# Blocks of two 64-row parts, each of its own expert, as column tiles in the routed-expert loop of an encoder layer

## The chip, the cores and the metric

One core of one Trainium2 chip runs the whole program in one launch. The metric is the device time of that launch in microseconds (us). The kernel before has a median of 2883.7 us over three runs (2883.22 to 2883.85). 

## The reference

One encoder layer runs over two sequences of 1024 tokens, 1024 features each, in float32. Its first half is attention beside a gated linear recurrence. Its second half is a mixture of experts, and the change lies there:

```python
def swiglu(x, w_in, w_out):
    g, up = jnp.split(x @ w_in, 2, axis=-1)
    return (jax.nn.silu(g) * up) @ w_out

def moe(u, p):
    ...
    _, idx = lax.top_k(jnp.where(expert_mask, choice, -jnp.inf), TOP_K)
    w = jnp.take_along_axis(scores, idx, axis=1)
    w = w / jnp.sum(w, axis=-1, keepdims=True) * ROUTED_SCALE
    routed = routed_experts(xt, idx, w, p['w_exp_in'], p['w_exp_out'])
    shared = swiglu(xt, p['w_sh_in'], p['w_sh_out'])
    return (routed + shared).reshape(B, S, D)
```

`routed_experts` sums, for each token, the results of its 6 experts out of 64, each weighted. An expert has a first weight of 1024 x 512 (2 MB) and a second of 256 x 1024 (1 MB). The 2048 tokens give 12288 rows of work. The reference's routing of these inputs is uneven: an expert has between 24 and 620 rows.

## The kernel before

The program runs in stages: `front` (modulation, projections, recurrence), `attention`, `mixing` (output projection, norms, shared expert, router, and the tables of the routing), then `experts`, then `output` (last norm). The change is in `experts`, in the tables that `mixing` makes for it, and in a few waits of `output`.

**Blocks.** `mixing` writes each expert's list of (token, weight) to DRAM as it ranks the tiles. Its `tables()` (from line 1814) rounds each expert's count up to blocks of 128 rows, sums these, and writes two rows of numbers to DRAM: `count_d` (the block after an expert's last, and the number of blocks) and `block_d` (the expert of each block). The loop has a number of turns read from `count_d`, and each turn does two blocks. It rounds up to whole pairs.

**What a block is.** TensorE does `first` (line 1252): eight k-slices of x (128 x 128, stationary) against the expert's first weight (512 columns, moving) into `pH`. ScalarE takes silu of one half of it (line 1141), VectorE multiplies by the other (`gate`, line 1181), TensorE transposes the result, 2 tiles (`gated`, line 1250), ScalarE copies these out (line 1151). `second` (line 1280) multiplies by the second weight into `pY` (named mx_pU in the trace), four matmuls of 512 columns. VectorE scales by the gate and the routing weight into `y` (`result`, lines 1199 and 1204). GpSimd adds `y` to the accumulator rows in DRAM.

**The order on TensorE** is a software pipeline: `first` of block b+1, with `gated` of block b in its middle, then `second` of block b.

**GpSimd's queue** is `add` (line 1113). For block b it copies the row numbers (`ex_sidx`, line 1114) and those of the gather of block b+4 (line 1090), waits for `y`, issues the scatter with addition (line 1120), issues four gathers of 128 x 256 for block b+4 (line 1096), and then waits until the scatter has landed and frees the buffer of `y`:

```python
            pool.wait_ge(y_ready, b + 2)
            ...
            nc.gpsimd.indirect_dma_start(acc_d, ..., y[:, u, :], None,
                                         compute_op=ALU.add).then_inc(scattered, 16)
            if more:
                gather(b + 4, u)
            if not last:

                pool.wait_ge(scattered, b * 16 + 16)
                pool.sem_inc(y_free, 1)
```

There are two buffers of `y` and two of gathered rows. VectorE turns the gathered rows (line 1177) into x, transposed, before it gates the block ahead of them.

**SyncE's queue** loads expert weights into a ring of four places. The load of expert e+4 waits for the last `second` of expert e, by a count that SyncE reads from `count_d` with `value_load` (line 1075). The tables are in DRAM, so each `value_load` is two register loads on the engine's own sequencer, TENSOR_LOAD in the trace: first the table's address, then the number. TensorE's queue reads the expert of each block in the same way (line 1239).

Of the kernel before, what the change touches and what calls it, by code (L numbers as in the profile page):

```python
# [19 lines left out]
P = 128  # L20
# [22 lines left out]
TOP_K = 6  # L43
# [5 lines left out]
RING = 4  # L49
CUMS = RING + 1 + N_EXP  # L50
# [968 lines left out]
def experts(nc, ctx, u2_d, acc_d, count_d, block_d, left, weights, cst, places_left, banks, signals, apart):  # L1019
# [7 lines left out]
    wi, wo, g2, xg, raw, gidx, w_in, gathered, raw_in = left  # L1027
# [4 lines left out]
    tables_out, z_stored, z_ready = signals  # L1032
    sem = lambda n: ctx.enter_context(nc.semaphore("ex_" + n))
    sidx = ctx.enter_context(nc.sbuf_tensor("ex_sidx", [P, 2], I32))
# [4 lines left out]
    G, tokf = piece(wsi, 8, 4), piece(wsi, 12).rearrange("p (c t) -> p c t", c=2)  # L1039
    tok, wgt, second = piece(wsi, 13).bitcast(I32), piece(wsi, 14), piece(wsi, 15)  # L1040
    y = piece(wso, 8, 8).rearrange("p (u d) -> p u d", u=2)
    spread = piece(wso, 0, 4).rearrange("p (c g a j) -> p c g a j", c=2, g=4, a=4)
    quarter = piece(wso, 4, 4).bitcast(I32).rearrange("p (b g) -> p b g", g=4)
    u2_q = u2_d.rearrange("t (a f) -> (t a) f", a=4)
# [5 lines left out]
    w_ready, gate_ready = sem("w_ready"), sem("gate_ready")  # L1050
    x_turned, h_mm, silu_ready, h_ready, g_mm, g_copied, y_mm, y_ready = (
        sem("x_turned"), sem("h_mm"), sem("silu_ready"), sem("h_ready"), sem("g_mm"), sem("g_copied"), sem("y_mm"), sem("y_ready"))
    MAXB = N_EXP + T * TOP_K // P

    def pairs(eng):


        return eng.value_load(count_d[:, CUMS:CUMS + 1], min_val=N_EXP - 3, max_val=MAXB) // 2

    def sync_part(sp):  # L1060
        sp.sem_inc(w_in[RING - 1], 32)
        def load(r, src_in, src_out):
            sp.dma_start(wi[:, r, :, :], src_in).then_inc(w_in[r], 16)
            sp.dma_start(wo[:, r, :, :], src_out).then_inc(w_in[r], 16)


        for r in range(RING):
            if r:
                load(r, w_exp_in[r].rearrange("(k p) f -> p k f", p=P), w_exp_out[r].rearrange("(c p) d -> p c d", p=P))
                sp.wait_ge(w_in[r - 1], 32)  # L1070
            sp.sem_inc(w_ready, 1)
        with sp.Fori(1, N_EXP // RING) as q:
            for r in range(RING):

                done = sp.value_load(count_d[:, bass.ds(q * RING + (r + 1), 1)], min_val=0, max_val=MAXB)
                sp.wait_ge(y_mm, done + 1)
                load(r, w_exp_in[bass.ds(q * RING + r, 1)].rearrange("a (k p) f -> p (a k) f", p=P),
                     w_exp_out[bass.ds(q * RING + r, 1)].rearrange("a (c p) d -> p (a c) d", p=P))

                sp.wait_ge(w_in[(r - 1) % RING], q * 32 + 32)  # L1080
                sp.sem_inc(w_ready, 1)
        sp.wait_ge(w_in[RING - 1], (N_EXP // RING + 1) * 32)
        sp.sem_inc(w_ready, 1)

    def gpsimd_part(pool):
# [17 lines left out]
        pool.wait_ge(quarter_ready, 2)  # L1103
# [32 lines left out]
    def scalar_part(act):  # L1136
# [5 lines left out]

        act.wait_ge(entries_mm, 1)
        nc.scalar.activation(wgt, pA[:, 1, 0:2 * P], ACT.Copy).then_inc(entries_ready, 1)
        silu(0)
        act.wait_ge(tables_out, 32)
        n = pairs(act)

# [11 lines left out]
        silu(last + 1)  # L1160
        gated_rows(last + 1)

    def vector_places(dve):
        dve.wait_ge(raw_in, 32)
# [965 lines left out]
```

## Time and profile before

| | |
|---|---|
| median of 3 runs | 2883.7 us |
| span of the profiled execution, first to last instruction | 2881.8 us |
| TensorE matmul busy | 2738.3 us (95%) |
| VectorE busy | 1581.8 us (55%) |
| GpSimd busy | 1076.2 us (37%) |
| ScalarE busy | 691.3 us (24%) |
| mean granted TensorE clock | 0.981 |
| matmuls of `first`, line 1263 | 937.2 us in 2080 |
| matmuls of `second`, line 1280 | 467.6 us in 1040 |
| scatters, line 1120 | 212.2 us in 130 |

The profiled execution has no separate time beside its span; the span is 1.9 us under the median of the runs. A float32 matmul shows as two records, so a block has 16 records of line 1263 and 8 of line 1280, and 130 blocks were run. The busy time of a matmul group is the union of its records. Busy time on GpSimd counts the issuing of indirect transfers, not their flight. A wait of an engine's sequencer that falls while the engine still works at what was queued before costs nothing.

### The profile page before, as it was taken

The page shows a single profiled execution, that of the slowest core. Times are in us where ns is not written, and L with a number is a line of the kernel's source. Part 1 is how long each engine was busy: PE and PEld are TensorE (multiplying, and loading weights), DVE is VectorE, ACT ScalarE, POOL GpSimd, SP SyncE. Part 2 cuts the span into 40 slices and gives each one's busy share as a digit, 9 for nine tenths or more (in the row PEclk, how much of TensorE's full clock was granted, in tenths as well). Part 3 has the DMA queues.
Part 4 walks back from the last instruction along what each step waited for, and adds up shares of the span by engine and source line. Part 5 has one row for each costly group of instructions (what it writes and reads, how often), then busy time and mean ns, then how long its engine had stood idle before and what let it go on. Part 6 is the DMA issues. An engine that isn't in the chain of part 4 may idle for free.

```text
span 2881.8 us, 31407 instructions
## 1 busy us (share of the span) xinstructions
PE 2738.3 (95%) x9145; PEld 1334.1 (46%) x9145; DVE 1581.8 (55%) x2551; ACT 691.3 (24%) x1204; POOL 1076.2 (37%) x1128
## 2 busy tenths in 40 slices
PE   7999999899999999899899999999999999999992
PEld 2345444455555455455444444444444444444440
DVE  4477356778877577778733344334343343333336
ACT  2354354366666311111100000000000000000004
POOL 2002001100000123233456656566565666556654
PEclk9999999899999999999899999999999999999996
DMA  9531010310000311311288798986978688899847
GB/s 350 182 115 55 19 33 8 128 44 12 12 12 8 136 59 59 109 60 59 76 268 233 229 324 228 315 253 166 285 220 264 183 248 248 257 306 287 244 96 255
DMA packets 189138, 464.37 MB, mean 161 GB/s; under 512 B 22524, under 2 KB 47294, under 8 KB 187646
## 3 DMA queue, kind: packets, MB, share of 16 engines
q1 hardware_dynamic: 138142, 311.89, 30.3%
q0 software_dynamic: 50912, 151.41, 21.3%
q8 instruction: 47, 0.77, 0.1%
q14 instruction: 37, 0.30, 0.0%
HBM read 359.28 MB, written 99.75 MB: 159 GB/s over the span
## 4 chain that ended last, share of the span: by engine, by line
PE 58%; DVE 4%; DMA 2%; issue 1%; POOL 1%; ACT 0%; DVEq 0%; SPq 0%; POOLq 0%
PE mx_pH L1263 30%; PE mx_pU L1280 15%; PE mx_pA L1901 3%; PE mx_pL L1901 3%; PE mx_pU L1963 2%; PE mx_pH L1926 2%; PE mx_pB L1934 1%; DMA s_acc<-mx_wso,ex_sidx 1%; PE mx_pB L1250 1%; DVE ring L1397 1%; DMA kT<-s_u,ex_gidx 1%; PE mx_pA L1938 0%; PE mx_pU L1911 0%; DVE mx_st L1723 0%; DMA ring<-s_acc 0%
## 5 line engine op out<-in xcount | busy, mean ns | idle before, releaser
L1263 PE MATMUL mx_pH<-ring,mx_wsi 128*128 (+1 forms) x2080 | 937.2, 593 | 6.4 <-DVE mx_h L1181 3.4
L1096 POOL DMA_INDIRECT kT<-s_u,ex_gidx x516 | 570.4, 1105 | 158.9 <-issue 153.5
L1263 PEld LDWEIGHTS mx_pH<-ring,mx_wsi 128*128 128x128 f32 x2080 | 385.4, 190 | 443.7 <-issue 443.7
L1280 PE MATMUL mx_pU<-qT,mx_hT 128*128 x1040 | 467.6, 592 | 1.5 <-DVE mx_wso L1204 1.5
L1177 DVE STREAM_TRANSPOSE mx_wsi<-kT 128x1024 f32<-128x1024 f32 x130 | 161.6, 1243 | 350.4 <-DMA kT<-s_u,ex_gidx 350.3
L1280 PEld LDWEIGHTS mx_pU<-qT,mx_hT 128*128 128x128 f32 x1040 | 197.5, 190 | 250.0 <-issue 250.0
L1120 POOL DMA_INDIRECT s_acc<-mx_wso,ex_sidx x130 | 212.2, 1632 | 189.5 <-DVE mx_wso L1204 126.7
L1204 DVE SCALAR_TENSOR_TENSOR mx_wso<-mx_pU,mx_wsi 128x1024 f32<-128x1024 f32 x130 | 166.9, 1284 | 186.5 <-PE mx_pU L1280 182.7
L1151 ACT ACTIVATE mx_hT<-mx_pB 128x256 f32<-128x256 f32 x130 | 49.8, 383 | 868.3 <-PE mx_pB L1250 868.3
L639 PE MATMUL fr_pF<-fr_uT,fr_wf 128*128 128x512 f32 x512 | 224.9, 595 | 1.3 <-ACT fr_uT L333 1.3
L1181 DVE TENSOR_TENSOR mx_h<-mx_silu,mx_pH 128x256 f32<-128x256 f32 x130 | 54.1, 416 | 305.9 <-ACT mx_silu L1141 305.6
L1199 DVE SCALAR_TENSOR_TENSOR mx_wsi<-mx_mrow,mx_wsi 128x1024 f32<-128x1024 f32 x130 | 166.5, 1281 | 0.1
L869 DVE TENSOR_REDUCE at_top<-at_pS 128x1 f32<-128x1024 f32 x128 | 155.8, 1217 | 16.4 <-PE at_pS L953 16.4
L1576 POOL MEMSET mx_half<- 128x32 f32 x1 | 0.1, 124 | 428.7 <-POOLq L1016 428.7
L826 ACT ACTIVATE at_pr<-at_pS,at_nm,head_rms 128x1024 f32<-128x1024 f32 x128 | 153.7, 1200 | 20.7 <-DVE at_nm L870 20.7
L639 PEld LDWEIGHTS fr_pF<-fr_uT,fr_wf 128*128 128x128 f32 x512 | 96.1, 190 | 121.3 <-issue 121.0
L953 PE MATMUL at_pS<-kT,qT 64*128 64x512 f32 x256 | 146.1, 652 | 2.2 <-PEq L729 2.2
L1141 ACT ACTIVATE mx_silu<-mx_pH 128x256 f32<-128x256 f32 x130 | 49.8, 383 | 406.3 <-PE mx_pH L1263 406.3
L953 PE MATMUL at_pS<-kT,qx 64*128 64x512 f32 x256 | 146.1, 652 | 0.0
L962 PE MATMUL at_pX<-mx_cst,at_pr 128*128 128x128 f32 x1024 | 138.8, 279 | 3.4 <-ACT at_pr L826 2.8
L976 PE MATMUL at_pO<-at_pT,v 128*64 128x256 f32 x1024 | 138.5, 392 | 0.6 <-DVE qT L892 0.6
L1593 POOL DMA_INDIRECT s_list<-mx_entry,mx_slots x96 | 93.9, 978 | 110.5 <-DVE mx_slots L1809 86.1
(317 smaller groups left out, 3166.6 us busy)
## 6 DMA issues: line engine op xcount, KB each, us to landing
ring<-in_w_exp_in SPq DMA_DIRECT2D x64, 2048.0 KB, 13.8
qT<-in_w_exp_out SPq DMA_DIRECT2D x64, 1024.0 KB, 16.3
fr_wq<-in_w_ada SPq DMA_DIRECT2D x32, 512.0 KB, 4.9
kT<-s_u,ex_gidx POOLq DMA_INDIRECT x520
fr_wf<-in_w_in SPq DMA_DIRECT2D x16, 512.0 KB, 5.7
s_u<-v SPq DMA_DIRECT2D x16, 512.0 KB, 2.6
ring<-s_acc SPq DMA_DIRECT2D x16, 512.0 KB, 13.1
y<-ring SPq DMA_DIRECT2D x16, 512.0 KB, 6.7
```

The lines of the kernel that those rows point to most:

```text
L639: m = nc.tensor.matmul(pF[:, u % 2, :], wf[:, n % 4, k, :], uT[:, k, h * 512:(h + 1) * 512], start=(k == 0), stop=(k == KD - 1))
L826: nc.scalar.activation(pr[:, n % 2, :], pS[:, n % 2, :], ACT.Exp, bias=nm[:, n % 16:n % 16 + 1], scale=head_rms(n), accum_out=rs[:, n % 16 ...
L869: step(nc.vector.tensor_reduce(top[:, n % 16:n % 16 + 1], pS[:, n % 2, :], AX.X, ALU.max, negate=True))
L953: m = nc.tensor.matmul(pS[:, n % 2, h * 512:(h + 1) * 512], q, kT[rows, b, g, :], start=True, stop=True)
L1096: nc.gpsimd.indirect_dma_start(xg[:, u, g, :], None, u2_q, bass.IndirectOffsetOnAxis(ap=gidx[:, u, g:g + 1].bitcast(U32), axis=0)).then_in ...
L1120: nc.gpsimd.indirect_dma_start(acc_d, bass.IndirectOffsetOnAxis(ap=sidx[:, u:u + 1].bitcast(U32), axis=0), y[:, u, :], None, compute_op=AL ...
L1177: nc.vector.transpose(xT[:, u, :, :].rearrange("p k (g j) -> p g k j", g=4), xg[:, u, :, :].rearrange("p g (k i) -> p g k i", i=S)).then_i ...
L1199: nc.vector.scalar_tensor_tensor(G, g2[:, 1, :], second[:, bass.ds(b, 1)], g2[:, 0, :], ALU.mult, ALU.add).then_inc(gate_ready, 1)
L1204: nc.vector.scalar_tensor_tensor(y[:, u, :], pY[:].rearrange("p a f -> p (a f)"), wgt[:, bass.ds(b, 1)], G, ALU.mult, ALU.mult).then_inc(y ...
L1263: m = nc.tensor.matmul(pH[:], xT[:, u, k, :], wi[:, bass.ds(slot, 1), k, :].rearrange("p a f -> p (a f)"), start=(k == 0), stop=(k == KD - 1))
L1280: m = nc.tensor.matmul(pY[:, h, :], hT[:, c, :], wo[:, bass.ds(slot, 1), c, h * 512:(h + 1) * 512].rearrange("p a d -> p (a d)"), start=(c ...
L1901: m = nc.tensor.matmul(out[:, h, :], src[:, j, i * P:(i + 1) * P], wo[:, which, j, h * 512:(h + 1) * 512], start=(j == 0), stop=(j == GQ - 1))
```

## The change

A block still has 128 rows, but they are two parts of 64 rows, each with an expert of its own. `tables()` rounds counts up to 64 rows, and puts part 2k below and part 2k+1 above in block k. `block_d` has three rows now: the lower part's expert, the upper part's, and the number 16 where the two differ (and for block 0), else 0.

TensorE does each k-slice as two matmuls of 64 stationary columns and 512 moving ones: the lower part writes rows 0 to 63 of `pH` with the weights in the ring, the upper part rows 64 to 127 with a copy of its expert's weights. ScalarE makes that copy for every block, in three pieces of the first weight and one of the second, also where both parts have one expert. `second` is split in the same way. The transposes of `gated` stay whole.

GpSimd reads the third row of `block_d` for each block and issues two scatters of 64 rows. Where the number is 16 the second waits until the first has landed.

```diff
-    MAXB = N_EXP + T * TOP_K // P
+    MINB, MAXB = T * TOP_K // P, P
+    IN_PARTS = ((0, 2), (2, 4), (4, 8))
...
         def add(b, u, more, last=False):
-            nc.gpsimd.tensor_copy(sidx[:, u:u + 1], tok[:, bass.ds(b, 1)]).then_inc(sidx_ready, 1)
+            mixed = pool.value_load(block_d[:, bass.ds(b + 2 * P, 1)], min_val=0, max_val=16)
+            nc.gpsimd.tensor_copy(sidx[0:ROWS, u, :], tok_of[0:ROWS, :, bass.ds(b, 1)].rearrange("p c a -> p (c a)")).then_inc(sidx_ready, 1)
...
-            nc.gpsimd.indirect_dma_start(acc_d, bass.IndirectOffsetOnAxis(ap=sidx[:, u:u + 1].bitcast(U32), axis=0), y[:, u, :], None,
-                                         compute_op=ALU.add).then_inc(scattered, 16)
+            for h, rows in enumerate((slice(0, ROWS), slice(ROWS, P))):
+                if h:
+
+                    pool.wait_ge(scattered, mixed + b * 32)
+                    passed(pool, apart)
+                nc.gpsimd.indirect_dma_start(acc_d, bass.IndirectOffsetOnAxis(ap=sidx[0:ROWS, u, h:h + 1].bitcast(U32), axis=0), y[rows, u, :], None,
+                                             compute_op=ALU.add).then_inc(scattered, 16)
             if more:
                 gather(b + 4, u)
             if not last:
 
-                pool.wait_ge(scattered, b * 16 + 16)
+                pool.wait_ge(scattered, b * 32 + 32)
                 pool.sem_inc(y_free, 1)
...
+        def first_weights(e):
+
+            act.wait_ge(in_loaded, e + 1)
+            slot = e % RING
+            for k0, k1 in IN_PARTS:
+                nc.scalar.activation(own_in(k0, k1), wi[:, bass.ds(slot, 1), k0:k1, :].rearrange("p a k f -> p (a k f)"), ACT.Copy).then_inc(in_ready, 1)
+
+        def second_weights(e):
+            act.wait_ge(out_loaded, e + 1)
+            nc.scalar.activation(own_out, wo[:, bass.ds(e % RING, 1), :, :].rearrange("p a c d -> p (a c) d"), ACT.Copy).then_inc(out_ready, 1)
...
         with act.Fori(0, n + 1) as t:
             for u in range(2):
                 b = t * 2 + u
+                act.reg_mov(there, expert_of(b + 2))
                 gated_rows(b)
                 silu(b + 1)
+                first_weights(kept(there))
+                act.wait_ge(y_mm, b + 2)
+                second_weights(kept(here))
+                act.reg_mov(here, kept(there))
...
         def first(b, u, e):
-            pe.wait_ge(w_ready, e + 2)
+
+            pe.wait_ge(in_loaded, e + 1)
             pe.wait_ge(x_turned, b + 1)
-            if not isinstance(b, int):
-                pe.wait_ge(h_ready, b)
+            pe.wait_ge(h_ready, b)
             slot = e % RING
-            for k in range(KD):
-                if k == KD // 2 and not isinstance(b, int):
-
+            for p, (k0, k1) in enumerate(IN_PARTS):
+                if k0 == KD // 2:
                     gated(b - 1)
-                m = nc.tensor.matmul(pH[:], xT[:, u, k, :], wi[:, bass.ds(slot, 1), k, :].rearrange("p a f -> p (a f)"),
-                                     start=(k == 0), stop=(k == KD - 1))
+                pe.wait_ge(in_ready, (b - 1) * len(IN_PARTS) + p + 1)
+                for k in range(k0, k1):
+                    nc.tensor.matmul(pH[low, :], xT[:, u, k, low], wi[:, bass.ds(slot, 1), k, :].rearrange("p a f -> p (a f)"), start=(k == 0), stop=(k == KD - 1))
+                    m = nc.tensor.matmul(pH[high, :], xT[:, u, k, high], own_in(k, k + 1), start=(k == 0), stop=(k == KD - 1))
             m.then_inc(h_mm, 1)
```

SyncE's two loads of an expert have a semaphore each now. The second weight's load is issued once that of the expert before has landed. In `output` the load of the last norm's rows waits for the last `first`, since the place of `ln` holds half of the copied weights.

GpSimd's queue, one turn's first block in the loop of `add`, before (`ex_sidx` is the copy of row numbers, line 1120 the scatter, line 1096 the gathers):

```order
L1114 COPY ex_sidx<-mx_wsi 128x1
L1089 REGISTER_ALU
L1090 ISA
L1090 COPY ex_gidx<-mx_wso 128x4
L1117 REGISTER_ALU
L1118 REGISTER_ALU
L1120 DMA s_acc<-mx_wso,ex_sidx 2176x1024
L1093 REGISTER_ALU
L1096 DMA kT<-s_u,ex_gidx 128x256 x4
L1126 ISA
```

The same block in the changed kernel (line 1139 is the scatter, 1110 the gathers, 1127 the reading of the third row):

```order
L1127 TENSOR_LOAD s_block_ptr
L1127 ISA
L1127 REGISTER_ALU
L1127 TENSOR_LOAD s_block
L1127 ISA x2
L1128 ISA
L1128 COPY ex_sidx<-mx_wsi 64x2
...
L1139 DMA s_acc<-mx_wso,ex_sidx 2176x1024
L1137 ISA
L1139 DMA s_acc<-mx_wso,ex_sidx 2176x1024
L1107 REGISTER_ALU
L1110 DMA kT<-s_u,ex_gidx 128x256 x4
```

Two register loads stand ahead of the copies, behind the wait for the landing of the block before, and the one scatter has become two with a wait (line 1137) between them.

TensorE's queue in the changed kernel, the middle of `first` (`v` and `mx_ln` are the places of the copied weights, `mx_pB` receives the transposes):

```order
L1317 MATMUL mx_pH<-ring,mx_wsi 64x512
L1318 MATMUL mx_pH<-v,mx_wsi 64x512
L1296 MATMUL mx_pB<-mx_cst,mx_h 128x128 x2
L1315 REGISTER_ALU
L1317 ISA
L1317 MATMUL mx_pH<-ring,mx_wsi 64x512
L1318 MATMUL mx_pH<-mx_ln,mx_wsi 64x512
```

Each matmul of 128 x 512 of before has become a pair of 64 x 512, lower part first, and the two whole transposes stand between pairs.

## Rows read from the trace of the kernel before

**Rows 1.** Windows of the expert stage: length, busy of each engine, PEclk, DMA share, GB/s.
```profile
core 0: us, PE busy (x) PEld busy (x) DVE busy (x) ACT busy (x) POOL busy (x), PEclk, DMA share, GB/s
...
1480.00:2830.00 1350.00, 1344.36 (x3322) 604.13 (x3320) 526.54 (x512) 98.08 (x256) 809.29 (x885) 1.00 0.81 239
```

**Rows 2.** Timeline of one block, and `y` and its scatter: start us, length us, engine, line.
```profile
2000.00 3.60 PE L1263 MATMUL mx_pH<-ring,mx_wsi 128*128 x8
...
2003.43 0.38 PE L1250 MATMUL mx_pB<-mx_cst,mx_h 128*128 128x128 f32 x2
...
2003.65 3.60 PE L1263 MATMUL mx_pH<-ring,mx_wsi 128*128 x8
...
2007.09 3.60 PE L1280 MATMUL mx_pU<-qT,mx_hT 128*128 x8
...
2010.52 3.60 PE L1263 MATMUL mx_pH<-ring,mx_wsi 128*128 x8
...
2010.83 1.28 DVE L1204 SCALAR_TENSOR_TENSOR mx_wso<-mx_pU,mx_wsi 128x1024 f32<-128x1024 f32 x1 [1.51 <-PE mx_pU L1280]
...
2012.92 1.63 POOL L1120 DMA_INDIRECT s_acc<-mx_wso,ex_sidx  x1 [2.46 <-DVE mx_wso L1204]
```

**Rows 3.** Timeline, GpSimd over two blocks and the start of a third.
```profile
1483.51 0.19 POOL L1114 COPY ex_sidx<-mx_wsi 128x1 int32 x1
...
1486.27 1.63 POOL L1120 DMA_INDIRECT s_acc<-mx_wso,ex_sidx  x1 [2.43 <-DVE mx_wso L1204]
1488.20 0.99 POOL L1096 DMA_INDIRECT kT<-s_u,ex_gidx  x1 [0.30 <-issue]
...
1492.01 2.00 POOL L1096 DMA_INDIRECT kT<-s_u,ex_gidx  x1 [0.30 <-issue]
1494.01 0.20 POOL L1114 COPY ex_sidx<-mx_wsi 128x1 int32 x1
...
1496.83 1.62 POOL L1120 DMA_INDIRECT s_acc<-mx_wso,ex_sidx  x1 [2.50 <-DVE mx_wso L1204]
...
1508.02 0.18 POOL L1114 COPY ex_sidx<-mx_wsi 128x1 int32 x1 [3.49 <-DMA s_acc<-mx_wso,ex_sidx]
...
1509.05 1.62 POOL L1120 DMA_INDIRECT s_acc<-mx_wso,ex_sidx  x1 [0.69 <-POOL ex_gidx L1090]
...
1516.30 0.20 POOL L1114 COPY ex_sidx<-mx_wsi 128x1 int32 x1
```

**Rows 4.** Waits of GpSimd, 1480 to 2830 us: total us, times, longest.
```profile
POOL ex_sidx L1114 <- DMA s_acc<-mx_wso,ex_sidx: 203.5, 65, 5.2
...
POOL s_acc L1120 <- DVE mx_wso L1204: 119.8, 55, 3.6
```

**Rows 5.** Timeline, SyncE: the issue of one expert's first weight.
```profile
1494.75 0.41 SPq L1063 DMA_DIRECT2D ring<-in_w_exp_in  x1
```

**Rows 6.** Line 1120 by itself: flight of the scatter.
```profile
DMA to landing us min/median/max: 5.9/6.7/11.3
```

**Rows 7.** Lines 1239 (TensorE's queue) and 1075 (SyncE's): register loads, ns min/median/max.
```profile
L1239 PEldq TENSOR_LOAD <-s_block x130: 661/820/3182, 1453.8 to 2801.0; - x130
...
L1239 PEldq TENSOR_LOAD <-s_block_ptr x128: 1068/1264/4047, 1463.7 to 2799.6; - x128
```
```profile
L1075 SPq TENSOR_LOAD <-s_count_ptr x59: 1140/4136/6166, 1496.0 to 2679.4; - x59
...
L1075 SPq TENSOR_LOAD <-s_count x59: 625/1396/2787, 1501.9 to 2681.0; - x59
```

**Rows 8.** Timeline, TensorE in attention: row tiles (L953), column tiles (L976), whole transposes (L962).
```profile
852.82 0.59 PE L953 MATMUL at_pS<-kT,qx 64*128 64x512 f32 x1
852.82 0.59 PE L953 MATMUL at_pS<-kT,qT 64*128 64x512 f32 x1
853.34 1.08 PE L976 MATMUL at_pO<-at_pT,v 128*64 128x256 f32 x8
854.36 1.09 PE L962 MATMUL at_pX<-mx_cst,at_pr 128*128 128x128 f32 x8
855.38 0.69 PE L953 MATMUL at_pS<-kT,qT 64*128 64x512 f32 x1
```

**Rows 9.** Groups: ScalarE passes of 1024 and 256 elements per partition.
```profile
L1349 ACT ACTIVATE mx_x<-ring 128x1024 f32<-128x1024 f32 x15 | 15.7, 1045 | 15.1 <-DMA ring<-s_acc 15.1
```
```profile
L1151 ACT ACTIVATE mx_hT<-mx_pB 128x256 f32<-128x256 f32 x130 | 49.8, 383 | 868.3 <-PE mx_pB L1250 868.3
```

More of the change, by code:

```diff
@@ L1016, in attention, with experts @@
     nc.all_engine_barrier()
-def experts(nc, ctx, u2_d, acc_d, count_d, block_d, left, weights, cst, places_left, banks, signals, apart):
+def experts(nc, ctx, u2_d, acc_d, count_d, block_d, left, weights, cst, places_left, own, banks, signals, apart):
     FH = 2 * D_E
@@ new lines, in tables, with rounded_up @@
+                part, over_sum, at, rows = tb[:, 0:2], tb[:, 2:4], tb[:, 4:6], tb[:, 6:9]
+                over_n = rows[:, 0:2]
+                by_part = lambda x: x.unsqueeze(1).to_broadcast([P, HALVES, N_EXP])
+                by_expert = lambda x: x.unsqueeze(2).to_broadcast([P, HALVES, N_EXP])
+                def rounded_up(out, x, n, least):
+                    step(nc.vector.tensor_scalar(out, x, 1.0 / n, 0.5 - 0.5 / n, ALU.mult, ALU.add))
+                    step(nc.vector.tensor_scalar(out, out, float(2 ** 23), None, ALU.add))
+                    step(nc.vector.tensor_scalar(out, out, -float(2 ** 23), least, ALU.add, ALU.max))
@@ L1825, in tables @@
-                over, part = junk[:, 0, 0:2, :], junk[:, 0, 2:4, :]
-                step(nc.vector.tensor_tensor(over, by_block(cum[:]), by_expert(pair(4)), ALU.is_le))
-                step(nc.vector.tensor_reduce(wk[:, 0:2], over, AX.X, ALU.add))
-                step(nc.vector.tensor_tensor(part, over, by_block(nblk), ALU.mult))
-                step(nc.vector.tensor_reduce(wk[:, 2:4], part, AX.X, ALU.add))
-                step(nc.vector.tensor_tensor(wk[:, 4:6], pair(4), wk[:, 2:4], ALU.subtract))
@@ L1836, in tables @@
-                step(nc.vector.tensor_scalar(sm[:, 6:7], cum[:, N_EXP - 1:N_EXP], -3.0, None, ALU.add))
+                for c in range(HALVES):
+                    i = nc.vector.tensor_scalar(part[:, c:c + 1], tok0[:], float(HALVES), float(c), ALU.mult, ALU.add)
+                step(i)
+                over, before = junk[:, 0, 0:HALVES, :], junk[:, 1, 0:HALVES, :]
+                step(nc.vector.tensor_tensor(over, by_part(cum[:]), by_expert(part), ALU.is_le))
+                step(nc.vector.tensor_reduce(over_n, over, AX.X, ALU.add))
@@ new lines, in tables @@
+                step(nc.vector.tensor_tensor(before, over, by_part(nblk), ALU.mult))
+                step(nc.vector.tensor_reduce(over_sum, before, AX.X, ALU.add))
+                step(nc.vector.tensor_tensor(at, part, over_sum, ALU.subtract))
+                step(nc.vector.scalar_tensor_tensor(at, over_n, float(T // ROWS), at, ALU.mult, ALU.add))
+                for c in range(HALVES):
+                    i = nc.vector.tensor_scalar(at[:, c:c + 1], at[:, c:c + 1], float(N_EXP * T // ROWS + c), None, ALU.min)
@@ L1837, in tables @@
+                rounded_up(done, cum[:], HALVES, 1.0)
+                nc.vector.tensor_copy(cumi[:, RING + 1:RING + 1 + N_EXP], done).then_inc(tables_ready, 1)
+                step(nc.vector.tensor_scalar(sm[:, 6:7], done[:, N_EXP - 1:N_EXP], -3.0, None, ALU.add))
                 nc.vector.tensor_copy(cumi[:, CUMS:CUMS + 1], sm[:, 6:7]).then_inc(tables_ready, 1)
```

203 lines of the change are left out of this document (114 added, 89 removed).

## The prediction

> **What bounds it now.** I read the windows first. In the 1350 us of the expert loop TensorE is busy for 1344, at full granted clock [rows 1], so TensorE is the bound there. The timeline gives its period: `first` starts at 2000.00 and again at 2010.52, so a block takes 10.52 us [rows 2]. Eight records take 3.43 us (2007.09 to 2010.52), 429 ns each. 24 of them are 10.30, and the two transposes between 2003.43 and 2003.65 add 0.22. 130 blocks are 130 x 10.52 = 1368 us. That is what the change wants to shorten.
>
> Next I looked for who would bind if TensorE were quicker. It is GpSimd, and it is close. Count one of its blocks from one copy of `ex_sidx` to the next [rows 3]. From 1508.02 to 1516.30 it takes 8.3 us without any wait for data. From 1483.51 to 1494.01 it takes 10.5, of which 2.43 - 0.69 = 1.7 are a wait for `y` (0.69 is the gap that stands there when `y` is ready). That leaves 8.8 us. From 1494.01 to 1508.02 it takes 14.0, 1.8 of them for `y`: 12.2 us, because the scatter issued at 1496.83 landed only 11.1 us later. It was issued 2.1 us after an expert's weights had begun to load [rows 5]. Such late landings cost GpSimd 203.5 us in 65 waits, and the waits for `y` were 119.8 us in 55 [rows 4]. A part of these 119.8 us is the fixed reaction: `y` is done at 2010.83 + 1.28 = 2012.11, the scatter starts at 2012.92 [rows 2], 0.8 us later, and 55 x 0.8 = 44. So GpSimd is truly idle for about 75 us, 0.6 per block: **it needs some 9.95 us of each 10.52.**
>
> **The change, part by part.**
>
> *Number of blocks.* The routing of these inputs makes 129 blocks of 128 rows, run as 130. Rounded up to 64 rows the counts give 223 parts, 112 blocks, run as 112. In 30 of these the two parts have different experts. An expert ends in 29 of those 30, so that the load of the next weights starts with them. In 26 more an expert ends without mixing, and 56 are plain. If nothing else changed, 18 x 10.52 = 189 us would go.
>
> *TensorE's pairs.* Attention already has column tiles of 64 in float32: eight records of 256 columns, four pairs, run from 853.34 to 854.36 [rows 8]. That is 1.02 us, 255 ns per pair. A whole-array record of 256 columns would be half of 429, 215 ns. So the tiles do run side by side, with 40 ns per pair on top. I take 429 + 40 = 469 ns per pair of 512 columns. The bounds are 429 (nothing on top) and 520, which is what a pair of row tiles with 512 columns takes (852.82 to 853.34). The column row is the same kind of tile, so it decides. In that place eight whole transposes take 1.02 us too, where eight at 107 would be 0.86, so leaving and entering the tiling costs 0.16 us. A block: 24 x 0.469 + 0.22 + 0.16 = 11.64 us, between 10.7 and 12.9.
>
> Of this the Trainium skill (TensorE: Matmul & The Clock Gate, Measured speedup vs the span model) says that tiles run side by side and each adds only about 4 ns. By that a block would be 24 x 0.433 + 0.38 = 10.8 us, an estimate by that page. The trace's 40 ns per pair disagrees, and I go by the trace.
>
> *ScalarE.* It gets 6144 elements per partition to copy for each block. By the 1.05 us for 1024 [rows 9] that is 6.3 us, and with its two passes of 0.38 about 7.0 us of 11.64. The first weights' copies start when `first` ends, and TensorE has 3.75 us of `second` before it needs the first of them (done after 1.7 us) and 7.5 before the third (done after 4.8). The second weight's copy starts at 4.8 and ends at 7.0, and ScalarE's next duty, the turned rows, comes at 7.9. So TensorE's work hides it. The cover is thin, 0.9 us. If it went, each missing us would be added to TensorE's 11.64. The register loads on this queue fall behind the last copy and cost nothing.
>
> *The other engines.* VectorE's work per block is unchanged. The tables are some ten more short steps beside TensorE's shared expert: nothing. SyncE's split semaphores let `first` start without the second weight: nothing while TensorE waits for no weights.
>
> *GpSimd.* This is the part on which the sum rests.
> - Two scatters for one. A scatter of 128 rows takes 1.63 us to issue [rows 3]. For 64 rows the bounds are 0.95 (a gather of 128 shorter rows) and 1.63; I take 1.2, nearer to the middle since half of the rows is left. 2 x 1.2 + 0.3 - 1.63 = +1.1 us per block.
> - A reading of the table. It stands behind the wait for the landing, so it can't be done early. TensorE's queue pays 1264 + 820 ns for the same reading, SyncE's 4136 + 1396 [rows 7]. TensorE's is the same table, so I take its 2.1 us, and 0.3 for the short steps between the two loads: 2.4 us from the landing on. Zero is the lower end where the gathers are still being issued, 5.5 the upper.
> - In the 30 mixed blocks the landing of the lower part. 128 rows land 5.9 to 11.3 us after the issue starts [rows 6]. 64 rows can't land before their issue and half of the flight, 1.2 + 4.3 / 2 = 3.3. Since a load of weights runs beside 29 of the 30, I take 7.4 us, and 3.3 and 11.3 as ends.
>
> Now three kinds of block, from copy to copy. The scatter starts 1.0 us in.
> - *Plain* (56): the second scatter starts at 2.5 and lands 6.2 later, at 8.7; the table is read by 11.1. TensorE's 11.64 is longer. 56 x 11.64 = 652.
> - *An expert ends, one expert* (26): weights load beside the scatter. Before, the gathers ended 7.3 us after the scatter began (1509.05 to 1516.30), and the 65 late landings came 203.5 / 65 = 3.1 us behind that, so 10.4 us after. I take 9.4 for half of the rows. From 2.5 that is 11.9, and the reading is done at 14.3. 26 x 14.3 = 372.
> - *Mixed* (30): the lower part lands at 1.0 + 7.4, the second scatter starts 0.8 later, at 9.2, lands 6.3 later, the reading is done at 17.9. 30 x 17.9 = 537.
>
> The sum is 1561 us, 13.9 per block, against 1368: **+193 us**. The end of the loop adds one more scatter and one reading on the path, +3. GpSimd can lag TensorE by a block or so, since there are two buffers, and that evens single blocks out; it can't help where the mean is over 11.64. Against the profiled 2881.8 this makes 3078. The median lies 1.9 above, so **3080 us**.
>
> What GpSimd's lag makes late is named too: the gather for block b+4 is issued behind both scatters, so VectorE's turn of the rows waits and TensorE's `first` behind it. TensorE should then stand idle for some 2.3 us per block.
>
> The Trainium skill (DMA: Bandwidth & Descriptors, Rules for kernel authors) speaks against one piece: two transfers to disjoint partition halves don't gain over one of 128 partitions. No row before shows a split scatter; the sum charges it 1.1 us of issue.
>
> **The rivals.**
>
> *GpSimd keeps up, TensorE stays the bound, faster.* 112 x 11.64 = 1304, -64 us: 2820. It needs a GpSimd mean under 11.64, when it needs 9.95 before anything is added. For it: the reading may hide under the gathers, and half of the blocks are plain. Against: with only 1.1 for the scatter and 3.3 + 0.8 on 30 of 112 blocks (1.1 mean) it is 12.1 already. The change pays from a mean of 12.2 us down. Were pairs as cheap as the page on TensorE has them, this case would be 112 x 10.8 = 1210, an estimate of 2726 by that page; the chance of this rival holds it.
>
> *GpSimd binds, but lightly.* Reading hidden in most blocks, the lower part landing at the quick end: 12.6 per block, 1411, +43 + 3: 2930.
>
> *The two column tiles don't run side by side with 512 columns.* Then a pair is 858 ns and a block 21 us, 112 x 21 = 2350, +980: 3865. The column-tile row speaks against it.
>
> *Landings and readings are slower,* as SyncE's 5.5 us: 30 x 21 + 26 x 17.4 + 56 x 12.5 = 1782, +414: 3300.
>
> **How the numbers follow.** GpSimd binding at 13 to 15.5 per block (my forecast) 0.60; lightly 0.16; slower landings and readings 0.08; TensorE the bound and faster 0.11; tiles one after another 0.02; gains and losses that cancel within 0.2% (6 us, about what a measurement of this kernel can tell from no change) 0.03. Slower by over 0.2% is then 0.86, the same 0.03, faster 0.11. The range goes from 12.4 per block (1389, +21 + 3: about 2905) to the slow rival's 3300. It leaves out the faster cases, the tiles that don't share, and a little at either end, some 0.2.
>
> **What would show it.** Right: line 1317 and 1318 records in 112 x 16 each with pairs some 469 ns apart; TensorE's busy share in the loop near 80%; its idle time released by VectorE's turn, and that by the gathers; GpSimd waiting for `y` almost never, for landings in most blocks, some at the second scatter; register loads of line 1127 of 2 us and more; ScalarE's copies never what TensorE waits for. Wrong: TensorE over 95% busy in the loop, or its waits released by ScalarE's copies of line 1176 (my cover of 0.9 us gone), or pairs far from 469 ns.

## The result, and the profile after

The changed kernel takes **3113.2 us** (median of four runs, 3113.0 to 3114.6) against 2883.6 of the kernel before on the same chip: **1.0798 times** as long, 95% interval 1.0783 to 1.0813. The forecast was 3080. The profiled execution spans 3111.4 us. Up to the expert stage nothing moved; the 230 us lie in the loop.

Windows of the loop, in the columns of [rows 1] (length, busy time of each engine, PEclk, DMA share, GB/s):

```profile
1480.00:3040.00 1560.00, 1279.11 (x5492) 400.82 (x5488) 443.00 (x439) 689.44 (x657) 808.77 (x868) 0.93 0.70 195
```

TensorE, the bound before, is busy for 1279 of 1560 us, 82%. Here are its waits and those of others, same stretch (total us, times, longest):

```profile
DVE mx_wsi L1227 <- DMA kT<-s_u,ex_gidx: 995.4, 107, 20.2
...
POOL ex_sidx L1128 <- issue: 347.8, 110, 7.1
...
POOL s_acc L1139 <- DMA s_acc<-mx_wso,ex_sidx: 166.9, 31, 8.4
POOL kT L1110 <- issue: 129.3, 423, 0.7
PE mx_pH L1317 <- DVE mx_h L1231: 155.9, 41, 12.0
...
PE mx_pU L1338 <- issue: 98.0, 48, 4.1
...
PE mx_pH L1317 <- ACT v L1176: 16.7, 2, 15.4
```

GpSimd's wait for `y`, 119.8 us in [rows 4], is not among them. In its place GpSimd stands 347.8 us before the copy of row numbers ("issue": no other engine released it; the reading of the table is what its queue does there) and 166.9 us before a second scatter, until the first has landed. VectorE waits for gathered rows in nearly every block, and TensorE behind it. The chain that ended last says the same, by engine and then by line: landings of scatters 16%, GpSimd's reading (POOLq L1127) 9%, where TensorE was to be the bound:

```profile
DMA 17%; issue 14%; PE 12%; POOL 10%; POOLq 10%; DVE 3%; ACT 0%; DVEq 0%; SPq 0%; ACTq 0%
DMA s_acc<-mx_wso,ex_sidx 16%; POOLq L1127 9%; POOL kT L1110 6%; POOL s_acc L1139 4%; PE mx_pA L1974 3%; PE mx_pL L1974 3%; PE mx_pU L2036 2%; PE mx_pH L1999 2%; PE mx_pB L2007 1%; PE mx_pH L1317 1%; DVE ring L1452 1%; PE mx_pA L2011 0%; DM
```

Register loads of the table on GpSimd's queue (line 1127) and on TensorE's (line 1283), ns min/median/max:

```profile
L1127 POOLq TENSOR_LOAD <-s_block_ptr x112: 1035/1170/5522, 1465.8 to 3047.6; - x112
...
L1127 POOLq TENSOR_LOAD <-s_block x112: 652/663/2857, 1467.5 to 3048.9; - x112
```
```profile
L1283 PEldq TENSOR_LOAD <-s_block x112: 656/778/2237, 1450.4 to 3015.9; - x112
...
L1283 PEldq TENSOR_LOAD <-s_block_ptr x110: 1056/1542/5219, 1466.9 to 3014.5; - x110
```

The timeline of GpSimd over two blocks and the start of a third, to be read as [rows 3]:

```profile
1806.99 0.18 POOL L1128 COPY ex_sidx<-mx_wsi 64x2 int32 x1 [1.08 <-issue]
...
1808.02 1.47 POOL L1139 DMA_INDIRECT s_acc<-mx_wso,ex_sidx  x1 [0.68 <-issue]
1809.79 2.02 POOL L1139 DMA_INDIRECT s_acc<-mx_wso,ex_sidx  x1 [0.30 <-issue]
1812.11 1.00 POOL L1110 DMA_INDIRECT kT<-s_u,ex_gidx  x1 [0.30 <-issue]
...
1817.99 0.18 POOL L1128 COPY ex_sidx<-mx_wsi 64x2 int32 x1 [1.09 <-issue]
...
1833.45 0.18 POOL L1128 COPY ex_sidx<-mx_wsi 64x2 int32 x1 [5.46 <-issue]
...
1834.47 1.47 POOL L1139 DMA_INDIRECT s_acc<-mx_wso,ex_sidx  x1 [0.68 <-issue]
1839.97 1.43 POOL L1139 DMA_INDIRECT s_acc<-mx_wso,ex_sidx  x1 [4.03 <-DMA s_acc<-mx_wso,ex_sidx]
...
1847.71 0.18 POOL L1128 COPY ex_sidx<-mx_wsi 64x2 int32 x1 [1.22 <-issue]
```

The first block takes 11.0 us: its reading stands mostly beside the gathers. (Its expert ends there, but the next weights had been asked for 18 us before, so nothing loads beside it.) The second takes 15.5, since the copy starts 5.46 us after the last gather. The third is mixed and takes 14.3. Over all 112 blocks the distance from copy to copy is 14.25 us in the mean.

Two stretches of TensorE's timeline (start, length). In the first the engine runs steadily:

```profile
1812.98 0.59 PE L1317 MATMUL mx_pH<-ring,mx_wsi 128*64 x1
1812.98 0.59 PE L1318 MATMUL mx_pH<-v,mx_wsi 128*64 128x512 f32 x1
1813.41 0.59 PE L1317 MATMUL mx_pH<-ring,mx_wsi 128*64 x1
...
1814.69 0.59 PE L1317 MATMUL mx_pH<-ring,mx_wsi 128*64 x1
...
1815.22 0.44 PE L1296 MATMUL mx_pB<-mx_cst,mx_h 128*128 128x128 f32 x2
1815.59 0.64 PE L1317 MATMUL mx_pH<-ring,mx_wsi 128*64 x1
```

In the second it has stood idle for 9.38 us:

```profile
1798.40 1.11 PE L1317 MATMUL mx_pH<-ring,mx_wsi 128*64 x1 [9.38 <-DVE mx_h L1231]
...
1799.30 1.06 PE L1317 MATMUL mx_pH<-ring,mx_wsi 128*64 x1
...
1800.15 1.06 PE L1317 MATMUL mx_pH<-ring,mx_wsi 128*64 x1
1800.16 1.06 PE L1318 MATMUL mx_pH<-v,mx_wsi 128*64 128x512 f32 x1
1801.00 1.06 PE L1317 MATMUL mx_pH<-ring,mx_wsi 128*64 x1
```

The two records of a pair start together, and pairs follow each other after 0.43 us. The gap of 0.90 us around the transposes (1814.69 to 1815.59) is 0.47 more than a pair. A block needs 24 x 0.428 + 0.47 = 10.74 us of TensorE, hardly over the 10.52 of before. After the idle stretch pairs come some 0.85 us apart, and the granted clock from 1798.4 to 1801.2 is 0.50, the lower of its two levels (1.2 GHz instead of 2.4): idle time costs a second time, and the granted clock of the loop is 0.93 where it was 1.00 [rows 1].

ScalarE's copies, in the groups:

```profile
L1176 ACT ACTIVATE v<-ring 128x1024 f32 x222 | 221.3, 1048 | 26.3 <-SPq L1076 26.3
...
L1176 ACT ACTIVATE mx_ln<-ring 128x2048 f32 x111 | 210.8, 1899 | 0.0
```

### The profile page after: what moved, and what is told of

It is laid out like the page before. It is cut to its first block, busy times and chain, and to the rows that moved or that the text cites. A ratio compares the mean times of both kernels' runs of the same rounds, so it can differ in the third digit from the quotient of the medians.

```text
span 3111.4 us, 38337 instructions
## 1 busy us (share of the span) xinstructions
PE 2673.3 (86%) x11344; PEld 1128.7 (36%) x11344; DVE 1498.4 (48%) x2482; ACT 1293.7 (42%) x1613; POOL 1078.0 (35%) x1114
## 4 chain that ended last, share of the span: by engine, by line
DMA 17%; issue 14%; PE 12%; POOL 10%; POOLq 10%; DVE 3%; ACT 0%; DVEq 0%; SPq 0%; ACTq 0%
DMA s_acc<-mx_wso,ex_sidx 16%; POOLq L1127 9%; POOL kT L1110 6%; POOL s_acc L1139 4%; PE mx_pA L1974 3%; PE mx_pL L1974 3%; PE mx_pU L2036 2%; PE mx_pH L1999 2%; PE mx_pB L2007 1%; PE mx_pH L1317 1%; DVE ring L1452 1%; PE mx_pA L2011 0%; DMA ring<-in_w_exp_in 0%; PE mx_pU L1984 0%; DVE mx_st L1781 0%
## 5 line engine op out<-in xcount | busy, mean ns | idle before, releaser
L1317 PE MATMUL mx_pH<-ring,mx_wsi 128*64 x1776 | 850.3, 624 | 181.1 <-DVE mx_h L1231 160.2
L1338 PE MATMUL mx_pU<-qT,mx_hT 128*64 x896 | 432.0, 628 | 104.1 <-issue 98.0
L1317 PEld LDWEIGHTS mx_pH<-ring,mx_wsi 128*64 128x64 f32 x1776 | 239.1, 143 | 691.7 <-issue 691.7
L1139 POOL DMA_INDIRECT s_acc<-mx_wso,ex_sidx x224 | 356.4, 1591 | 283.9 <-DMA s_acc<-mx_wso,ex_sidx 170.9
L1318 PE MATMUL mx_pH<-v,mx_wsi 128*64 128x512 f32 x888 | 445.7, 649 | 0.0
L1339 PE MATMUL mx_pU<-mx_mrow,mx_hT 128*64 128x512 f32 x896 | 432.3, 628 | 0.0
L1318 PE MATMUL mx_pH<-mx_ln,mx_wsi 128*64 128x512 f32 x888 | 404.8, 598 | 0.0
L1180 ACT ACTIVATE mx_mrow<-qT 128x2048 f32 x111 | 211.3, 1904 | 116.0 <-PE mx_pU L1339 108.1
L1176 ACT ACTIVATE v<-ring 128x1024 f32 x222 | 221.3, 1048 | 26.3 <-SPq L1076 26.3
L1176 ACT ACTIVATE mx_ln<-ring 128x2048 f32 x111 | 210.8, 1899 | 0.0
L871 DVE TENSOR_REDUCE at_top<-at_pS 128x1 f32<-128x1024 f32 x128 | 155.8, 1217 | 15.2 <-PE at_pS L955 15.2
```

What stands on the lines that cost most here:

```text
L871: step(nc.vector.tensor_reduce(top[:, n % 16:n % 16 + 1], pS[:, n % 2, :], AX.X, ALU.max, negate=True))
L1176: nc.scalar.activation(own_in(k0, k1), wi[:, bass.ds(slot, 1), k0:k1, :].rearrange("p a k f -> p (a k f)"), ACT.Copy).then_inc(in_ready, 1)
L1180: nc.scalar.activation(own_out, wo[:, bass.ds(e % RING, 1), :, :].rearrange("p a c d -> p (a c) d"), ACT.Copy).then_inc(out_ready, 1)
L1317: nc.tensor.matmul(pH[low, :], xT[:, u, k, low], wi[:, bass.ds(slot, 1), k, :].rearrange("p a f -> p (a f)"), start=(k == 0), stop=(k == K ...
L1318: m = nc.tensor.matmul(pH[high, :], xT[:, u, k, high], own_in(k, k + 1), start=(k == 0), stop=(k == KD - 1))
L1338: nc.tensor.matmul(pY[low, h, :], hT[:, c, low], wo[:, bass.ds(slot, 1), c, cols].rearrange("p a d -> p (a d)"), start=(c == 0), stop=(c = ...
```

## The experiments

The first theory was the forecast's own: GpSimd binds, by the reading, the two scatters and the wait between them in mixed blocks. The rivals were single causes and, as it turned out, a second bound behind the first. Each ratio is to the kernel before, timed beside it on the same chip (2882 to 2884 us), with its 95% interval; it is worked out from several runs and can lie up to 0.4% from the quotient of the medians.

**The changed kernel with GpSimd's reading moved** behind the gathers, ahead of the wait for the landing:

```diff
-            mixed = pool.value_load(block_d[:, bass.ds(b + 2 * P, 1)], ...)
+            mixed = pool.snap(both, ...)
...
                 gather(b + 4, u)
+                pool.reg_mov(both, pool.value_load(block_d[:, bass.ds(b + 2 * P + 1, 1)], ...))
```

> The changed kernel, with the table of block b+1 read behind the gathers of block b and ahead of the wait for its landing, so that the reading falls beside the flight of the scatter. If GpSimd's queue is the bound, the reading (1170 + 663 ns and 0.3 around it, 2.1 us per block) leaves the path in most of 112 blocks, all but where TensorE's own 10.7 us then bind: some -170 us, about 2940, and the mixed waits stay. If TensorE (its clock, its tiles) or ScalarE's copies are the bound, it stays at 3113.

Measured: 2991.1 us, ratio 1.0353 (1.0316 to 1.0389), 122 less where 170 was expected. About half of the loss hung on where one table number is read.

**Upper parts to accumulator rows of their own**, so that no block waits between its scatters. The second set of rows is zeroed by 17 DMAs in `mixing` and added by 16 in `output`; the reading stays.

```diff
-                if h:
-                    pool.wait_ge(scattered, mixed + b * 32)
-                    passed(pool, apart)
...
+            pool.dma_start(z[:, t, :], acc_d[T + P + t * P:T + P + (t + 1) * P, :], accum_op=ALU.add).then_inc(loaded[t], 16)
```

> The changed kernel, with the upper parts added into 2048 accumulator rows of their own, so that the two scatters of a block never meet and the wait between them goes; split and reading stay. The output stage adds the second rows by 16 accumulating transfers. If the 30 mixed blocks (17.4 us on GpSimd against 13.1 of the others) pay for the wait: -130 us, and the second rows cost some +30 at the end: about 3010. If the wait is hidden anyway: 3113 + 30 = 3143.

Measured: 3062.2, ratio 1.0632 (1.0595 to 1.067). The gain is 51 us, half of what was expected. By the trace the mean distance from copy to copy fell from 14.25 to 13.47 us, 87 us over 112 blocks: mixed blocks went from 17.4 to 13.7 us, the others rose a little, and the second rows take the rest back outside the loop (see the seventh experiment).

**The same without GpSimd's reading**, whose number nothing uses any more:

> The run with own rows for the upper parts, and the reading of the table gone, since nothing waits by it any more. If GpSimd is the bound: 2.1 us less on 112 blocks, down to where TensorE's 10.7 us bind in some: some -170 from the run before, about 2840. If the reading is hidden: no change from the run before.

Measured: 3042.6 (median of three runs, 3022.9 to 3049.0; a fourth took 3073.9), ratio 1.0517 (1.0474 to 1.0561): 20 less by the medians and 33 by the ratios, instead of 170. TensorE now stood for 181 us ahead of `second` with no other engine to release it, where it had been 124: something else bound.

**The same with one scatter of 128 rows**, which the two sets of rows allow: GpSimd's work per block is then that of the kernel before.

> As the run before it, and one scatter of 128 rows in place of two of 64 (the upper part's row numbers are moved by the offset of its own rows). GpSimd then needs what it needed in the kernel before, some 9.95 us, under TensorE's 10.7 per block: 112 x 10.8 = 1210 against 1368, and +30 for the second rows: about 2755, TensorE over 95% busy in the loop. If column tiles or ScalarE's copies were the trouble, it would stay over 2884.

Measured: 3091.8, ratio 1.0716 (1.0674 to 1.0759). This was the worst miss, by 337 us, and with less work for GpSimd the kernel was 49 us slower than with two scatters. GpSimd now waited for `y` and the chain ran over TensorE (47%), so another bound stood close behind GpSimd. TensorE's wait ahead of `second` from 1480 to 3000 us, and the register loads of its queue:

```profile
PE mx_pU L1338 <- issue: 204.1, 106, 5.5
```
```profile
L1283 PEldq TENSOR_LOAD <-s_block x112: 672/1336/2247, 1453.8 to 2968.7; - x112
...
L1283 PEldq TENSOR_LOAD <-s_block_ptr x110: 1081/3204/6188, 1468.0 to 2966.5; - x110
```

Their medians add up to 4.5 us, against 2.3 in the changed kernel and 2.1 before [rows 7]. Timeline of the block in which this shows:

```profile
1819.29 0.38 SPq L1074 DMA_DIRECT2D ring<-in_w_exp_in  x1
...
1822.45 0.44 PE L1296 MATMUL mx_pB<-mx_cst,mx_h 128*128 128x128 f32 x2
...
1826.42 0.38 ACT L1195 ACTIVATE mx_hT<-mx_pB 128x256 f32<-128x256 f32 x1 [5.17 <-issue]
...
1829.55 0.64 PE L1338 MATMUL mx_pU<-qT,mx_hT 128*64 x1 [3.08 <-issue]
```

An expert's weights begin to load at 1819.29. The turned rows are ready before 1823, but ScalarE, whose queue does its own reading ahead of `gated_rows`, copies them at 1826.42. Then TensorE starts `second` at 1829.55, held by its reading ("issue"). TensorE's two loads ran from 1822.84 to 1828.83, ScalarE's from 1819.81 to 1826.08. Readings are long where weights have just been asked for: in the changed kernel a reading of GpSimd's that ends within 12 us of that takes 4.6 us in the median (27 of them) and any other 2.0 (84); on TensorE's queue it is 5.0 (50) against 2.1 (58), and in this kernel 6.0 (58) against 3.2 (51).

The same reading stands at the same place in the kernel before, where TensorE never waited for it. The traces show what changed. There it starts 5.8 us (median) before the last record of `first` starts, and takes 3.0 us from the start of its first load to the end of its second. Here, and in the changed kernel, it starts only 3.0 us before the last pair, and here it takes 4.6 so measured. In matmul records that lead is the same, some 14 (13.5 of 429 ns, 7 pairs of two). So the queue seems to run ahead by a number of instructions and not by a time, and splitting each matmul in two has halved the cover. That is an estimate from these starts; no run varied it.

**One reading per block added to the kernel before**, unused, behind the wait for the landing:

```diff
         def add(b, u, more, last=False):
+            pool.value_load(block_d[:, bass.ds(b, 1)], ...)
             nc.gpsimd.tensor_copy(sidx[:, u:u + 1], ...)
```

> The kernel before, and in GpSimd's queue one reading of the blocks' table ahead of each block's copies, its value unused. If GpSimd has only 0.6 us to spare in 10.52, the 2.1 us of the reading (less where the last gather still runs) lengthen each of 130 blocks by 1 to 1.5: +130 to +195, about 3045. If it had room: 2884.

Measured: 3128.6, ratio 1.0858 (1.0838 to 1.0878). **One unused reading costs 246 us**, 1.9 per block, where 3045 was expected: alone it makes the kernel before slower than the whole change does. GpSimd needed 9.95 us of each 10.52, so the reading's full price is 1.9 + 0.57 = 2.45 us, an estimate from that slack that averages disturbed and undisturbed ones.

**The kernel before with its scatter split in two** of 64 rows, without a wait between them:

```diff
+            for h, rows in enumerate((slice(0, P // 2), slice(P // 2, P))):
+                nc.gpsimd.indirect_dma_start(acc_d, ... sidx[0:P // 2, u, h:h + 1] ..., y[rows, u, :], None,
+                                             compute_op=ALU.add).then_inc(scattered, 16)
```

> The kernel before, with each scatter of 128 rows as two of 64, no wait and no reading. Two take 1.45 + 0.3 + 1.45 where one took 1.63, +1.6 us per block, 0.6 of it into GpSimd's room: 130 x 1.0 = +130, about 3010. If the issue of the scatter were hidden: 2884.

Measured: 2899.8, ratio 1.0062 (1.0045 to 1.0079), +17 us, not the 126 that went with the expected 3010. Its scatters, ns min/median/max, and who waited for them to land:

```profile
L1122 POOL DMA_INDIRECT s_acc<-mx_wso,ex_sidx x260: 1401/1437/1936, 1473.1 to 2846.2; - x130
...
  POOL ex_sidx L1115: 117.5, 62
```

Issuing half of the rows costs nearly as much as all (1437 ns against 1630), so GpSimd issues for 2 x 1.44 + 0.3 - 1.63 = 1.55 us more. But it waits less for landings, 117.5 us in place of 203.5, and the rest fills the slack: 0.13 per block comes out, 0.7 with the slack. The Trainium skill (DMA: Bandwidth & Descriptors, Rules for kernel authors) says that two transfers to disjoint partition halves don't gain over one; this run agrees, and the loss is small only while GpSimd has slack.

**The kernel before with the second set of rows** zeroed and added, and nothing scattered into it; the diff is that of the second experiment without its loop part.

> The kernel before, with the second accumulator rows zeroed in the front stage and added in the output stage, but nothing scattered into them: the price of the second rows alone. 8 MB more are read at some 330 GB/s: +25 us, 10 to 40: about 2910. Zeroing lies beside the front stage's TensorE work and costs nothing.

Measured: 2918.0, ratio 1.0124 (1.0107 to 1.0141), +35 us. That sum stands in every kernel with rows of their own, so the gain by dropping the wait in the second experiment was nearer to 51 + 35 = 86, which is what its loop gave up (87).

Next came the readings of the other two queues, with the single scatter. **ScalarE's behind the copies of the first weights, one block early:**

```diff
-                act.reg_mov(there, expert_of(b + 2))
                 gated_rows(b)
                 silu(b + 1)
                 first_weights(kept(there))
+                act.reg_mov(later, expert_of(b + 3))
                 act.wait_ge(y_mm, b + 2)
```

> The one-scatter run, with ScalarE's reading of the next upper expert moved: it stood behind the second weight's copy and ahead of the turned rows, and stands now behind the first weight's copies, one block earlier, ahead of the wait for `second`. In the one-scatter run this reading is 5% of the chain that ended last, 154 us, and TensorE lost 203 us ahead of `second`. If it is what binds once GpSimd is relieved: -150 us, about 2940. If TensorE's clock or tiles bind: no change from 3092.

Measured: 3084.3, ratio 1.066 (1.0599 to 1.0722): no gain clear of noise by itself, where some 150 us were expected.

**TensorE's too, behind `second`, one block early:**

```diff
                 first(b + 1, 1 - u, kept(there))
-                later = expert_of(b + 2)
                 second(b)
                 pe.reg_mov(here, kept(there))
-                pe.reg_mov(there, later)
+                pe.reg_mov(there, kept(next_one))
+                pe.reg_mov(next_one, expert_of(b + 3))
```

> As the run before it, and TensorE's reading moved as well: behind `second` in place of ahead of it, one block earlier. If the readings of these two queues are the whole loss, TensorE is the bound at 10.7 to 11 us per block: 2884 - 150 + 35 (second rows), about 2770. If the loss lies in late weights or in the clock: about 2940 still.

Measured: 2899.5, ratio 1.0043 (1.0028 to 1.0057), 185 less, but 130 over the expected 2770. Ahead of `second` TensorE's reading had outlasted its cover; there TensorE no longer stands. It now stands 55.7 us in 28 times ahead of `first`, where the reading has moved to.

**The single scatter again with nothing moved**, but the two readings take the number from the table as it lies in SBUF:

```diff
-            return pe.value_load(block_d[:, bass.ds(b, 1)], ...)
+            return pe.value_load(block_row[0:1, bass.ds(b, 1)], ...)
```

> The one-scatter run, with ScalarE's and TensorE's readings where they were, but from the table's rows in SBUF in place of DRAM: one register load in place of two. If a reading from SBUF takes under 1 us also beside the loads of weights, nothing of the 203 us stays: about 2800. If it is as slow as one from DRAM: about 3090.

Measured: **2809.0** (2800.8 to 2811.6), ratio **0.9729** (0.971 to 0.9748). 283 us go by the source of two numbers per block, and this version beats both kernels, and the readings moved early by 90 us. (The kernel before was not run with its TensorE reading from SBUF; its TensorE idled for only 6 of 1350 us.) Pairs of tiles and ScalarE's copies are all in this run, so they are not what made the change slow. TensorE's register loads, and the windows of its loop:

```profile
L1283 PEldq TENSOR_LOAD <-mx_junk x112: 297/303/488, 1452.1 to 2688.6; - x112
```
```profile
1480.00:2740.00 1260.00, 1203.24 (x5498) 393.26 (x5494) 452.45 (x440) 689.91 (x661) 662.82 (x766) 0.98 0.84 246
```

One load of 0.3 us in place of two, in this run never over 0.49, and TensorE is busy for 95% of the stretch (82% in the changed kernel, over 99% before).

**The changed kernel with all three readings early** (the edits of the first, eighth and ninth), everything else as the change has it:

> The changed kernel with all three readings moved to where their queues have time (GpSimd's behind the gathers, ScalarE's behind the first weight's copies, TensorE's behind `second`), the two scatters and the wait in mixed blocks kept, no second rows. The hoist of GpSimd's alone gave 2991. If GpSimd's queue with the mixed waits then binds, little more comes: about 2960; if the other two readings bound that run in part: 2850 to 2900.

Measured: 2935.0, ratio 1.0165 (1.014 to 1.0191): 178 less than the changed kernel, 56 less than with GpSimd's reading moved alone. So the other two readings count here as well, and something of the change is left that they don't explain.

**The changed kernel with all three readings from SBUF**, nothing moved; the diff is that of the tenth, with GpSimd's `block_row[2:3, ...]` added:

> The changed kernel with one edit: the three readings per block (GpSimd's third row, TensorE's first row, ScalarE's second row) come from the same table where it lies in SBUF, in place of its copy in DRAM. Order of work, two scatters, the wait between them in mixed blocks: all as in the changed kernel. Run e10 showed such a reading as one register load of 0.28 us (ScalarE) and 0.30 us (TensorE). Theory A (the readings are the loss, the split is not): GpSimd's cycle falls by the 1035 to 1170 and 652 ns of its two loads, less 0.3, so by 1.5 us in plain blocks (13.1 to 11.6), by more where weights load (13.0 to 11.2), and in mixed ones from 17.4 to 15.2; 56 x 11.6 + 26 x 11.2 + 30 x 15.2 = 1397 against 112 x 14.25 = 1596, so 3113 - 199 = 2914 us; less where two buffers of y let GpSimd lag, so 2870 to 2915. Theory B (the two scatters and the landing of the lower part bind, and a reading only lies beside a landing): no more than what hiding GpSimd's reading gave in e1, 2990. Theory C (with the waits for tables gone the mixed blocks hide under the lag and only TensorE's 10.73 us count): 2810, as e10 with its single scatter.

Measured: 2927.7, ratio 1.0153 (1.0135 to 1.0171), 13 over theory A's 2914 and its range, far from B and C. What is left, by its waits and chain:

```profile
POOL s_acc L1139 <- DMA s_acc<-mx_wso,ex_sidx: 211.6, 31, 8.2
...
POOL ex_sidx L1128 <- issue: 56.6, 22, 4.1
POOL ex_sidx L1128 <- DMA s_acc<-mx_wso,ex_sidx: 55.6, 19, 4.8
```
```profile
PE 21%; DMA 19%; issue 12%; POOL 9%; DVE 4%; POOLq 2%; ACT 0%; DVEq 0%; SPq 0%; ACTq 0%
DMA s_acc<-mx_wso,ex_sidx 17%; PE mx_pH L1317 6%; POOL kT L1110 5%; PE mx_pA L1974 3%; POOL s_acc L1139 3%; PE mx_pL L1974 3%; PE mx_pU L1338 3%; PE mx_pH L1999 2%; PE mx_pU L2036 1%; PE mx_pB L2007 1%; POOLq L1127 1%; DMA kT<-s_u,ex_gidx 1
```

The stand before the copies fell from 347.8 us to 56.6 with no releaser and 55.6 for landings, 112 in all; that at the second scatter rose from 166.9 to 211.6 in 31 times, 6.8 us each. From copy to copy a plain block takes 10.4 us in the mean (13.1 in the changed kernel), one in which an expert ends 12.1 (13.0), and a mixed one still 16.9 (17.4); with the single scatter a mixed one takes 12.5. Theory A had 11.6, 11.2 and 15.2 for the three kinds. So its total came near by errors that cancel, and its claim that the split costs nothing fails: mixed blocks keep nearly all of their price.

## Why the prediction was right

The sign, the bound and the size came out as forecast: GpSimd binds at 14.25 us per block, where 13.9 was predicted. The path was right too, but the closeness of the total is in part luck, since errors of 15 to 82 us cancel in it. Step by step:

- **GpSimd's kinds of block.** The predicted sum was 56 x 11.64 + 26 x 14.3 + 30 x 17.9 = 1561. Measured means give 56 x 13.1 + 26 x 13.0 + 30 x 17.4 = 1594. The 33 us between them are the 33 between forecast and result, and they are a balance: +82 from the plain blocks, -34 from those in which an expert ends, -15 from the mixed ones. **Plain blocks were charged 1.5 us too little: that is the step that was most off.** A block with nothing beside it does take 11.0 us (1806.99 to 1817.99), the 11.1 of the sum. But its reading was costed as undisturbed and its landing as quick, and in 31 of the 55 plain blocks that another follows the next copy started more than 2.5 us, up to 7.1, after the last issue, as at 1833.45. In 18 of the 31 the next expert's first weights had been asked for less than 10 us before the reading began; in the others the reading took at most 2.6 us, and it was the landing that came late (or, in the last three, there were no gathers ahead of it). The stand falls from 3.5 us in the mean to 0.8 when the reading comes from SBUF. I had let a load of weights disturb only the block in which its expert ends. But weights are asked for when TensorE ends a block, and GpSimd lags: 56 of the 60 loads in the loop were issued while GpSimd was one or two blocks behind TensorE (40 of 60 in the kernel before, never two), and 24 fell into its plain blocks.
- **The reading, 2.4 us.** Right: its loads take 1170 + 663 ns in the median, 2.0 us with the steps between them where no weights load, and added to the kernel before it costs 2.45.
- **The second scatter, +1.1 us.** Two errors met. I took 1.2 us for the issue of 64 rows; it is 1.47, for the price hardly follows the rows. But in the kernel before a split scatter raised GpSimd's need by only 0.7, since later issues wait less for landings.
- **The mixed wait.** Right in size: from the first scatter to the second 7.1 us in the mean, where 7.4 + 0.8 was predicted, and from there to the next copy 9.1, where 8.7 was. It is the one part of the change that stays dear when readings are cheap. Between the last and the tenth experiment lie 119 us, and the tenth carries the 35 of the added rows: two scatters, the wait and GpSimd's reading together cost some 154, an estimate from three runs that doesn't part them further. The wait alone was worth 86 in the second experiment, where the readings still came from DRAM.
- **TensorE's pairs, 469 ns.** Wrong, and one of the signs that the forecast itself had named. They take 428 ns, nothing on top, so a block is 10.74 us and not 11.64. This did enter the sum: plain blocks were charged TensorE's 11.64. With 10.74 they would have gone by GpSimd's own 11.1, 56 x 0.54 = 30 us less, and the forecast would have been 3050. The error of the pairs thus hid a part of the error on plain blocks. The Trainium skill (TensorE: Matmul & The Clock Gate, Measured speedup vs the span model) had some 4 ns per added tile; the trace agrees with it to within about 5 ns, and the 40 ns that I read off attention's pairs belonged to that place.
- **TensorE's and ScalarE's readings, costed at nothing.** Under GpSimd's lag this held by the chain, in which `first` of the loop has 1%; no run moves these two alone. It is the gap in the argument: I named no cover for TensorE's reading, and the cover that the kernel before had (5.8 us) has shrunk to 3.0. It was next in line. With GpSimd relieved the kernel stayed at 3092, and 283 us went when the two readings became short. The rival "GpSimd keeps up" (2820) would therefore not have come about by a quick GpSimd alone.
- **ScalarE's copies, 6.3 us.** Right: 2 x 1.05 + 2 x 1.90 = 6.0, and TensorE waited for them three times in the stretch, 17.6 us in all.

So the 230 us lost are, net, 186 by three table readings (the last experiment; the kernel before has TensorE's too, but never stood at it) and 45 by the rest: the mixed wait and second scatter against 18 blocks fewer. These parts don't add up freely. Each reading hides behind the others while they stand: taking GpSimd's off the path gave 122 us in the changed kernel and some 20 to 33 where the upper parts had rows of their own.

## What to carry to other kernels

A number read from DRAM inside a loop is two register loads one after the other on the sequencer, and it was longest just when weights load; read it from SBUF, or a block ahead (SBUF was 90 us better with the single scatter, 7 with two), and count it on every queue that has one. Count its cover again when an edit changes how many instructions the queue holds: splitting the matmuls halved it here. Ask at which block of a lagging queue a transfer will really fall. When an edit relieves the bound, ask what each other queue does in the same gap: removing the largest cost first can look like no gain at all. And a wait that only some blocks pay is paid in large part where the waiting queue also issues the next blocks' gathers: here 86 us came back of the 167 that GpSimd stood at it.

## What the runs showed of the hardware

- Register loads from DRAM take 1170 + 663 ns in the median on GpSimd and up to 5.5 + 2.9 us beside weight transfers; from SBUF the number is one load of 278 (ScalarE) to 303 ns (TensorE) in the median, at most 488 with two such readings per block and 993 with three. The Trainium skill (Runtime: NRT & Kernel Launch, the preamble/postamble breakdown) gives about 1.3 us for a load of registers from HBM; the median address load of 1.17 us is near it, the stretch is not in it.
- Ahead of the last matmul of `first`, TensorE's queue reached its reading 5.8 us early with whole matmuls and 3.0 us early with pairs, some 14 matmul records in both (an estimate from medians).
- An indirect scatter of 64 rows takes 1.44 to 1.47 us to issue in the median, one of 128 rows 1.63.
- Two column tiles of 64 in float32 with 512 columns run side by side at no measurable extra, 428 ns for a pair of records; leaving and entering the tiling for two whole transposes costs 0.47 us with the transposes.
- Seventeen DMAs that zero 8.5 MB in DRAM and sixteen that add 8 MB of it to SBUF cost 35 us together, though the zeroing is issued beside other work.
